# A hybrid decoder layer: the combine stage's row gathers, in one run behind the low halves or in four chunks between them

### What is the reference?

```python
def block(args):
    xb, eb, gb = args                       # 128 tokens, their expert numbers, their gates
    u = u_tab[eb]
    act = jax.nn.gelu(jnp.einsum('thkd,td->thk', u, xb), approximate=False)
    return jnp.einsum('thk,thkd->td', gb * act, v_tab[eb])

y = lax.map(block, (xt.reshape(nb, PEER_BLOCK, d), ...))
h = h + y
```

### Which lines change?

`step_rows` gets two halves, one for even and one for odd groups. From the second group on, GpSimd makes the low halves of columns 0 and 1, writes the indices, issues three gathers, makes those of column 2, issues three, makes those of column 3, and issues three and three. Ahead of each chunk it waits until VectorE has used the three buffers of that chunk in the group before, and does one more addition of a 128x1 tile. The first group keeps its order.

```diff
-    step_rows = sb(ctx, "step_rows", [P, BOTH], I32)
+    step_rows = sb(ctx, "step_rows", [P, 2, BOTH], I32)
...
-                after(pool, step_ok, 2 * g)
-                after(pool, row_used, BOTH * g)
...
-                for j in ORDER:
-                    pool.indirect_dma_start(row[j], None, u_rows if of_u and j < ONE else v_rows,
-                                            IndirectOffsetOnAxis(step_rows[:, j:j + 1], 0)).then_inc(row_in[j], 16)
+                def indices():
+
+                    after(pool, step_ok, 2 * g)
+                    if not is_first(g):
+                        after(pool, row_used, BOTH * g - BOTH)
...
+                def gather(i):
+
+                    if not is_first(g):
+                        after(pool, row_used, BOTH * g + (3 * i + 3 - BOTH))
+                        pool.tensor_tensor(spare[:, 2 + i:3 + i], zero[:, :], zero[:, :], ALU.add)
+                    for j in ORDER[3 * i:3 * i + 3]:
+                        pool.indirect_dma_start(row[j], None, u_rows if of_u and j < ONE else v_rows,
+                                                IndirectOffsetOnAxis(step_rows[:, par, j:j + 1], 0)).then_inc(
+                                                    row_in[j], 16)
...
+                else:
+                    low_v(0)
+                    low_w(0)
+                    low_v(1)
+                    low_w(1)
+                    indices()
+                    gather(0)
+                    low_v(2)
+                    low_w(2)
+                    gather(1)
+                    low_v(3)
+                    low_w(3)
+                    gather(2)
+                    gather(3)
```

More of the change, by code:

```diff
@@ L1569, in combine @@
     zero = sb(ctx, "zero", [P, 1], F32)
-    spare = sb(ctx, "spare", [P, 2], F32)
+    spare = sb(ctx, "spare", [P, 2 + TWO], F32)
     v_in = [sems(f"v_in{s}") for s in range(2)]
@@ L1705, in body @@
             def body(g, par, half, of_u):
[L1706 to L1714, removed]
@@ L1725, in body, with low_v @@
-                for j in ORDER:
-                    pool.indirect_dma_start(row[j], None, u_rows if of_u and j < ONE else v_rows,
-                                            IndirectOffsetOnAxis(step_rows[:, j:j + 1], 0)).then_inc(row_in[j], 16)
+                def low_v(c):
+                    pool.wait_ge(v_hi, CPG * g + (c + 1))
+                    pool.tensor_tensor(vl[:, par, c, :], vf[:, c % 2, :], vh[:, par, c, :],
+                                       ALU.subtract).then_inc(v_lo, 1)
@@ new lines, in low_w @@
+                def low_w(c):
+                    pool.wait_ge(w_hi, CPG * g + (c + 1))
+                    pool.tensor_tensor(wl[:, par, c, :], at[:, par, c, :], wh[:, par, c, :],
+                                       ALU.subtract).then_inc(w_lo, 1)
+                def indices():
+                    after(pool, step_ok, 2 * g)
+                    if not is_first(g):
+                        after(pool, row_used, BOTH * g - BOTH)
+                    pool.tensor_tensor(spare[:, 0:1], zero[:, :], zero[:, :], ALU.add)
+                    pool.tensor_copy(step_rows[:, par, 0:ONE], rows[:, 1, ds(ONE * g, ONE)])
+                    pool.tensor_copy(step_rows[:, par, ONE:BOTH],
+                                     rows[:, 0, ds(TWO * g + SEL, TWO)]).then_inc(step_ok, 1)
+                    pool.wait_ge(step_ok, 2 * g + 1)
+                    pool.tensor_tensor(spare[:, 1:2], zero[:, :], zero[:, :], ALU.add).then_inc(step_ok, 1)
@@ new lines, in body @@
+                if is_first(g):
+                    for c in range(CPG):
+                        low_v(c)
+                    for c in range(CPG):
+                        low_w(c)
+                    indices()
+                    for i in range(TWO):
+                        gather(i)
+                else:
[3 more added lines that the diff above has]
+                    low_w(1)
+                    indices()
+                    gather(0)
[6 more added lines that the diff above has]
+                    gather(3)
```

### What does the profiler show before the change?

The page is one execution under the profiler, slowest core; times in us unless marked ns, Lnnn a source line. Parts: engine busy times, 40 slices in busy tenths (PEclk is TensorE's granted clock), DMA queues, the critical chain, the costliest instruction groups (busy, mean ns, idle before and its releaser), DMA issues. The chain is left out here.

```text
span 3222.8 us, 47024 instructions
## 1 busy us (share of the span) xinstructions
PE 2946.5 (91%) x15880; PEld 1644.7 (51%) x15880; DVE 2117.0 (66%) x3995; ACT 1109.0 (34%) x1480; POOL 1718.9 (53%) x1490
## 2 busy tenths in 40 slices
PE   6998779899999999899999999599989979999987
PEld 3444754455555555577777766244434424444333
DVE  2598964211777778677777753477777757777767
ACT  4333353222444444355555553221212211121212
POOL 1213442011444443455555557677887876777884
PEclk9999788999999999999999999799999989999999
DMA  3200012111333333377777777899999996999996
GB/s 114 74 26 14 0 53 85 40 39 39 105 109 114 114 114 109 126 278 249 273 249 271 249 276 248 274 321 328 334 337 340 331 327 244 322 319 326 320 323 236
DMA packets 260395, 648.59 MB, mean 201 GB/s; under 512 B 16992, under 2 KB 115552, under 8 KB 257136
## 3 DMA queue, kind: packets, MB, share of 16 engines
q1 hardware_dynamic: 186176, 378.33, 33.4%
q0 software_dynamic: 74160, 269.52, 23.6%
HBM read 542.39 MB, written 105.91 MB: 201 GB/s over the span
## 5 line engine op out<-in xcount | busy, mean ns | idle before, releaser
L91 POOL TENSOR_TENSOR w_low<-w_ring,w_high 128x1024 f16<-128x1024 f32 x164 | 367.4, 2241 | 1040.6 <-ACT w_ring L86 1040.5
L1664 PE MATMUL psum<-vh,wh 128*128 128x512 bf16 x1536 | 598.5, 390 | 142.5 <-POOL wl L1713 108.9
L1245 PE MATMUL psum<-region_y,w_high 128*128 128x384 f16 x2048 | 672.6, 328 | 18.1 <-POOL w_low L91 16.4
L1246 PE MATMUL psum<-region_y,w_high 128*128 128x384 f16 x2048 | 670.3, 327 | 0.0
L1247 PE MATMUL psum<-region_y,w_low 128*128 128x384 f16 x2048 | 670.3, 327 | 0.0
L1665 PE MATMUL psum<-vl,wh 128*128 128x512 bf16 x1536 | 597.3, 389 | 0.0
L1666 PE MATMUL psum<-vh,wl 128*128 128x512 bf16 x1536 | 596.4, 388 | 0.0
L1680 ACT ACTIVATE vh<-w_ring 128x1024 bf16<-128x1024 f32 x128 | 134.9, 1054 | 896.6 <-DMA w_ring<-in_v_t_dram 836.4
L1775 DVE TENSOR_TENSOR region_x<-region_x,psum 128x1024 f32<-128x1024 f32 x192 | 234.0, 1219 | 153.7 <-PE psum L1666 122.1
L1664 PEld LDWEIGHTS psum<-vh,wh 128*128 128x128 bf16 x1536 | 153.3, 100 | 344.4 <-issue 147.3
L1709 POOL TENSOR_TENSOR vl<-w_ring,vh 128x1024 bf16<-128x1024 f32 x128 | 272.8, 2132 | 40.9 <-ACT vh L1680 40.4
(11 more groups left out here) (235 smaller groups left out, 4960.3 us busy)
## 6 DMA issues: line engine op xcount, KB each, us to landing
w_ring<-in_u_t_dram SPq DMA_DIRECT2D x128, 512.0 KB
w_ring<-in_v_t_dram SPq DMA_DIRECT2D x128, 512.0 KB
acts_dram<-ge SPq DMA_DIRECT2D x128, 384.0 KB
gates_dram<-scores SPq DMA_DIRECT2D x24, 2048.0 KB
gt<-gates_dram SPq DMA_DIRECT2D x32, 1536.0 KB, 9.5
at<-acts_dram SPq DMA_DIRECT2D x32, 1536.0 KB, 13.5
w_ring<-in_w_stream_dram SPq DMA_DIRECT2D x20, 512.0 KB, 3.2
w_ring<-in_w_q_dram SPq DMA_DIRECT2D x16, 512.0 KB, 3.3
```

The source lines that it names most:

```text
L91: pool.tensor_tensor(self.wl[:, s, :], self.wf[:, s, :], self.wh[:, s, :], ALU.subtract).then_inc(self.w_lo, 1)
L1245: pe.matmul(a, uh[:, par, row], xh[:, n, cols], start=(n == 0), stop=False)
L1246: pe.matmul(a, uh[:, par, row], xl[:, n, cols], start=False, stop=False)
L1664: pe.matmul(a, wh[:, par, c, rows], vh[:, par, c, cols], start=(c == 0), stop=False)
```

### How fast was the old version?

| | |
|---|---|
| time, median of three | 3220.35 us |
| the profiled execution | 3224.61 us, span 3222.8 us |
| mean granted TensorE clock | 0.957 |
| busy over the span: PE, DVE, ACT, POOL | 91%, 66%, 34%, 53% |
| the combine stage | about 2000 us to the end |
| 3000 to 3100 us: PE, DVE, ACT, POOL busy | 93.15, 71.55, 20.70, 80.86 us |
| 3000 to 3100 us: DMA | 91% busy, 324 GB/s |

### What was expected?

The prediction took a loop through GpSimd, close above three floors, as the bound. About 33 us a group instead of 34.5, 1.6 us less in some 30 groups, saves 48 us: 3172 us, range 3135 to 3215.

### Faster or slower?

Change in run time: -2.4%.

The kernel takes 3146.11 us, the median of four runs (3133.13 to 3153.25), against 3220.22 us before: a ratio of 0.9764 (95% interval 0.9742 to 0.9785), 74 us less. The profiled execution is the fastest of the four (3133.13 us, span 3131.3 us), and the one before lies 4 us above its median, so the two traces show 91.5 us, some 17 us more of a gain than the medians do.

A forecast was written before the change was run, and what follows sets the result against it.

The forecast's parts named there:

- The loop through GpSimd: Combine stage: last take, twelve gathers, eight low halves before TensorE's next group; TensorE waits 35.8 us in 450 us for GpSimd.
- The activations: SyncE's loads: column buffers free earlier, next activations reached some 10 us earlier; VectorE's 41.0 us of waits should mostly go.
- GpSimd's small additions: Three small operations and waits added to GpSimd in each group, estimated to cost 0.5 to 1 us a group.
- the size of the gain per group: Combine stage: from 34.5 to about 33 us a group, 1.6 us less in some 30 groups, 48 us.
- floors: Lower limits per group: GpSimd about 32.5 us, TensorE 31.9, DMA engines 32.4; not reached together, so about 33 us.
- The strongest way to the other side: Last low halves stand behind a late sixth take; TensorE starts every group about 1 us later, 3250 us; slower: 0.09.

### Why the prediction came true in direction, and in what it fell short

**The main cause** of the 74 us is that GpSimd no longer waits for VectorE to use the last rows of a group before it issues the first gathers of the next. With the four chunks and their own waits, but the low halves back in front of all gathers as before, the kernel took 3149.99 us, against 3146.11 us with the whole change and 3220.22 us before: this alone gives 70 of the 74 us. With the new order kept and the whole group's wait put back it took 3800.15 us, and with each chunk waiting for three rows too many 3317.1 us.

**The loop through GpSimd** was named as the bound: last take, twelve gathers, eight low halves, while TensorE has work for one group only. That was right. GpSimd's wait for VectorE fell from 32.8 to 1.8 us between 2120 and 2540 us, TensorE's wait for GpSimd from 32.2 to 8.9 us, and the alternation of 38 and 31 us a group went with them.

**The activations** were to be loaded some 10 us earlier and VectorE's waits for them to go mostly. The first half held: in one group before, the load was issued at 2402.23 us and VectorE was free for it at 2410.5, 8 us later; after, 2409.12 and 2428.46 us, 19 us later. The second half failed: the stage's waits for them went from 82.1 to 48.3 us, a fall of two fifths, because the load now takes 20.7 us to land instead of 13.5. And that fall comes without the earlier load too: with the chunks' own waits, but the low halves back in front of all gathers, the load was issued 11 us ahead in one group and took 12.9 us to land, and the stage's waits for it came to 50.1 us; the time was 4 us longer, within the spread.

**GpSimd's small additions**, put at 0.5 to 1 us a group, fit: a round without a wait took 32.15 us (from 2252.01 to 2284.16 us of the trace after), where the round before, 32.3 us less the 0.8 us wait for a column in it, was 31.5 us.

**The step that failed is the size of the gain per group**, 1.6 us for some 30 groups, 48 us in all (34.5 less 33, the two figures given for a group, makes 1.5). In the two traces it was 34.97 - 32.28 = 2.69 us in steady groups. Both figures missed. The group before was put at 34.5 us from one pair of groups; over 24 steady groups of the same trace it is 34.97 us. The group after was put at about 33 us, half a microsecond above floors of 32.5 us for GpSimd, 31.9 for TensorE and 32.4 for the DMA engines, as these would not be reached together. All three floors were lower: GpSimd's round took 32.15 us; the DMA engines moved 356 to 358 GB/s at 97%, 368 GB/s for each full share, which makes 11.5 / 368 = 31.3 us a group; and TensorE's clock rose from 0.96 to 1.00 once its pauses were gone, 408.25 / 1884 x 144 = 31.2 us. In the profiled execution the group sits on GpSimd's round, 32.28 us. The median execution took 13 us more, and if that is spread over the 32 groups, an estimate, its group takes some 32.7 us; so half a microsecond for the meeting of the floors was about right there, and the floors under it were too high. Beyond the steady groups, the five around the middle of the stage gave 22.3 us in place of some 8; GpSimd's longest wait there went from 25.9 to 11.2 us.

**Where the gain ends.** With one of the eight low halves of a group cut to one element, 1.5 us less work for GpSimd, the median stayed where it was (3146.13 us, between 3131.81 and 3158.3); with the gates loaded for two groups only, 14% fewer bytes, the kernel took 3132.34 us, and with both 3105.6 us. So the floors do matter as a group, as the prediction had it: two of them, the loads and GpSimd's round, stand side by side, and taking work from one brings little or nothing until the other gives way too.

The Trainium skill (DMA: Bandwidth & Descriptors, Specifications) puts the HBM limit of one NeuronCore at about 358 GB/s, half of the 716 GB/s of a stack. One core ran here, and after the change it moved 358 GB/s from 2120 to 2540 us and 356 GB/s from 2680 to 3060 us, close to it; but one slice of 78 us in the profile after moved 368 GB/s, so this case does not show it as an edge.

**The strongest way to the other side**, low halves that wait behind late takes, did not come about with the waits as they stand: in the 24 steady groups chunks waited 1.8 us in all. It is real, though, and near: with each chunk waiting for three more rows the kernel took 3317.1 us.

### What carries over to other kernels?

When an engine reuses several buffers in one loop, let it wait for each buffer's own last reader: one wait for all of them ties the loop to the slowest, and the trace shows it as groups that alternate between a long and a short step. Work placed behind such a wait is delayed with it, so an interleaved order pays only once the waits are loose; here the new order with the whole wait cost 580 us and, with loose waits, brought nothing measurable. An engine without gaps is not yet the only limit: take work off it, and if waits for something else fill the place, there are two limits, and only cutting both pays in full.

### What did the runs show of the hardware?

The busy share of the DMA engines does not by itself say how long a load takes to land. With the whole change 1.5 MB of activations took 20.7 us to land and 128 gathered rows 8.7 to 9.3 us, against 13.5 and 6.6 to 6.8 us before, while the DMA share went from 91 to 93% up to 97%. But with the four chunks and their own waits, and the low halves in front of all gathers as before, the share was 97% as well, and the loads landed as they did before the change (the stretches of that kernel, then its DMA issues):

```profile
2120.00:2540.00 420.00, 397.85 (x1827) 177.91 (x1826) 322.56 (x394) 92.20 (x104) 365.44 (x358) 1.00 0.97 348
2680.00:3060.00 380.00, 369.49 (x1692) 165.38 (x1690) 301.59 (x261) 81.88 (x92) 332.10 (x321) 0.99 0.97 350
```

```profile
at<-acts_dram SPq DMA_DIRECT2D x32, 1536.0 KB, 12.9
...
region_y<-in_u_rows_dram,step_rows POOLq DMA_INDIRECT x128, 6.6
region_y<-in_v_t_dram,step_rows POOLq DMA_INDIRECT x128, 6.7
```

With the change's order and one low half in eight cut short, at 348 and 344 GB/s, the activations took 21.0 us. So the longer landing came with the change's order, in which the gathers stand between the low halves and the loads start earlier; which part of it does this was not tested. With that order and 14% fewer bytes, at 87%, they took 9.4 us and the rows 5.7 to 6.0 us. Nor does the spread between executions go by the share alone: over four each it was 20 us with the change and 7 us in the old order, both at 97%, and 1.3 us at 87%.

A pause of TensorE costs more than its length: in the kernel with the whole group's wait in the new order, the granted clock fell to 0.50 within a pause of 20 us and the first 4 us of matmuls behind it ran at that level, the lower of its two (1.2 GHz); over the stretch it was 0.80, and a matmul took 263.33 / 1135 = 232 ns instead of 217 with the change. The Trainium skill (TensorE: Matmul & The Clock Gate, Part 1) describes this gate, 1.2 GHz when the engine has been idle and 2.4 GHz when it has been busy, and the trace agrees, with 0.50 in the pause and 1.00 ahead of it and later. Both kernels with later waits missed their expectations upwards for this reason in part: 33.2 to 33.4 us of TensorE work a group in place of 31.
